# Counts and places moved between two row lists, and row parts between weight units, at the start of an expert stage

## The diff under test

On VectorE alone, the calls of `counts` and `places` go from behind the second list's rows to a place between the rows of the first and the second list. The four `rows_low` calls of the first expert go from behind the gate rows to a place between the low parts of the first and the second weight unit.

```diff
                 picks(0)
                 picks(1)
                 rows_of(0)
+                counts()
+                places()
                 rows_of(1)
...
             def experts():
-                counts()
-                places()
                 low(0)
+                for j in range(4):
+                    rows_low("ahead", 0, j)
                 low(1)
                 gate_rows(3)
-                for j in range(4):
-                    rows_low("ahead", 0, j)
                 low(2)
                 for e in range(E):
                     expert_turn(e // 2, e % 2, e < E - 1, e < E - 1)
```

## The computation

```python
def moe_ffn(x, w_router, e_gate, e_up, e_down):
    logits = jnp.einsum('btd,de->bte', x, w_router, preferred_element_type=jnp.float32)
    top_v, top_i = lax.top_k(logits, TOP_K)
    w = jax.nn.softmax(top_v, axis=-1)
    gates = jnp.sum(jax.nn.one_hot(top_i, N_EXPERTS, dtype=jnp.float32) * w[..., None], axis=-2)
    out = jnp.zeros(x.shape, jnp.float32)
    for e in range(N_EXPERTS):
        out = out + gates[..., e:e + 1] * swiglu(x, e_gate[e], e_up[e], e_down[e]).astype(jnp.float32)
    return out.astype(x.dtype)
```

## Baseline

| what | before |
|---|---|
| time, median of 3 runs | 1722.75 us (1721.08 to 1723.79) |
| profiled execution, its time | 1719.13 us |
| its span | 1717.3 us |
| TensorE matmul busy | 1585.3 us, 92% |
| VectorE busy | 759.7 us, 44% |
| ScalarE busy | 648.9 us, 38% |
| chain that ended last | PE 79%, DVE 12%, ACT 2% |
| low parts of weights on that chain (DVE wl L1962) | 4% |

### Its profile

The page is one execution under the profiler, slowest core; times in us unless marked ns, Lnnn a source line. Parts: engine busy times, 40 slices in busy tenths (PEclk is TensorE's granted clock), DMA queues, the critical chain, the costliest instruction groups (busy, mean ns, idle before and its releaser), DMA issues.

```text
span 1717.3 us, 24109 instructions
## 1 busy us (share of the span) xinstructions
PE 1585.3 (92%) x9625; PEld 1365.1 (79%) x9626; DVE 759.7 (44%) x1111; ACT 648.9 (38%) x879; POOL 451.1 (26%) x353
## 2 busy tenths in 40 slices
PE   6999899999999999999989989999789999999992
PEld 3998668879999999999779866786667888777782
DVE  2206665251222222222540556534787455755753
ACT  4411444352111111111261225624377443745732
POOL 1330235325333333333433113532320110110001
PEclk9999999999999999999999999999999999999996
DMA  9320675104222222222212035320599765885924
GB/s 364 120 81 14 223 254 182 64 29 178 74 73 73 73 73 73 73 73 73 73 60 101 31 111 189 131 98 0 211 353 329 228 216 198 305 284 178 331 80 148
DMA packets 41989, 250.18 MB, mean 146 GB/s; under 512 B 4992, under 2 KB 7168, under 8 KB 15904
## 3 DMA queue, kind: packets, MB, share of 16 engines
q1 hardware_dynamic: 34912, 224.57, 36.7%
q0 software_dynamic: 6256, 21.56, 4.7%
q10 hardware_dynamic: 720, 2.62, 0.4%
HBM read 229.33 MB, written 19.46 MB: 145 GB/s over the span
## 4 chain that ended last, share of the span: by engine, by line
PE 79%; DVE 12%; ACT 2%; issue 2%; DMA 2%; POOL 2%; SPq 0%; DVEq 0%; POOLq 0%; ACTq 0%
PE ps L408 28%; PE ps L833 13%; PE ps L727 8%; PE ps L851 6%; PE ps L694 5%; DVE wl L1962 4%; PE ps L523 3%; PE ps L556 2%; DVE smn L1672 2%; PE ps L567 2%; DVE probs L1688 2%; DMA raw<-stream 1%; PE ps L643 1%; PE ps L421 1%; PE ps L457 1%
## 5 line engine op out<-in xcount | busy, mean ns | idle before, releaser
L1080 POOL TENSOR_TENSOR wl<-raw,wh 128x2048 fp32r<-128x2048 f32 x55 | 254.4, 4635 | 481.9 <-ACT wh L1265 481.9
L833 PE MATMUL ps<-wh,xg 128*128 128x512 f32 x768 | 250.4, 397 | 12.9 <-DVE wl L1962 5.2
L408 PE MATMUL ps<-hn_h,wh 128*128 128x320 f32 x1088 | 250.6, 311 | 9.4 <-ACTq L1466 8.4
L408 PE MATMUL ps<-hn_h,wl 128*128 128x320 f32 x1088 | 247.9, 309 | 0.0
L408 PE MATMUL ps<-hn_l,wh 128*128 128x320 f32 x1088 | 247.7, 309 | 0.0
L408 PEld LDWEIGHTS ps<-hn_h,wh 128*128 128x128 f32 x1088 | 181.3, 188 | 13.0 <-ACTq L1466 11.0
L408 PEld LDWEIGHTS ps<-hn_l,wh 128*128 128x128 f32 x1088 | 181.9, 188 | 0.0
L408 PEld LDWEIGHTS ps<-hn_h,wl 128*128 128x128 f32 x1088 | 181.8, 188 | 0.0
L833 PEld LDWEIGHTS ps<-wh,xg 128*128 128x128 f32 x768 | 146.1, 190 | 44.8 <-issue 9.1
L833 PE MATMUL ps<-wl,xg 128*128 128x512 f32 x384 | 151.0, 393 | 0.0
L1265 ACT CAST wh<-raw 128x2048 fp32r<-128x2048 f32 x59 | 111.0, 1904 | 82.1 <-PE ps L408 47.0
(11 more groups left out here) (272 smaller groups left out, 2922.5 us busy)
## 6 DMA issues: line engine op xcount, KB each, us to landing
raw<-stream SPq DMA_DIRECT2D x155, 1024.0 KB, 5.0
raw_x<-stream SPq DMA_DIRECT2D x48, 1024.0 KB, 6.9
sum_d<-zero POOLq DMA_DIRECT2D x7, 512.0 KB, 5.8
x<-x SPq DMA_DIRECT2D x5, 512.0 KB, 10.2
hn_d<-hrow ACTq DMA_DIRECT2D x5, 512.0 KB, 2.6
eacc<-sum_d SPq DMA_DIRECT2D x5, 512.0 KB, 6.5
y<-x SPq DMA_DIRECT2D x5, 512.0 KB, 2.8
hn_d<-zero POOLq DMA_DIRECT2D x2, 512.0 KB, 10.2
```

Source lines behind the costliest of these rows:

```text
L408: last = mm(o, w_of(hi[sl], k), xp[:, k, xc[0]:xc[1]], start=(k == 0 and hi is wh and xp is hn_h), stop=(k == KC - 1 and hi is wl))
L833: last = mm(bank(b + st, 0, 512), xg[h][:, kk, part, st * 128:(st + 1) * 128], w[:, k * 512:(k + 1) * 512], start=(kk == 0 and i == 0), st ...
L1080: nc.gpsimd.tensor_tensor(wl[s][:, :], raw[s][:, :], wh[s][:, :].bitcast(F32), ALU.subtract).then_inc(wl_ready, 1)
```

## Expected

A chain from VectorE to TensorE was taken to bound the first expert's turn: 1.9 us gained on VectorE, but the fourth unit 2.9 us later, 0.8 us won back, some 2 us lost; forecast 1724.5 us, range 1720.5 to 1728.5.

## Measured

Change in run time: +0.40%.

The changed kernel took 1727.39 us (median of 20 runs, 1717.99 to 1733.54); the kernel before took 1721.24 us in 20 runs beside it (1714.76 to 1724.72). The ratio is 1.0040 (1.0028 to 1.0052): slower by 6.15 us. A second set of 12 runs gave 1726.96 against 1723.77 us, ratio 1.0012 (0.9993 to 1.0032). Ratios and their intervals are taken over all runs; the quotient of the two medians alone is 1.0036 in the first set.

A forecast was written before the change was run, and what follows sets the result against it.

The forecast's parts named there:

- the bank wait: TensorE before its gate rows: the second list's copy frees a bank later, so they begin at about 1227.15, not 1222.21.
- a clock that falls in the wait: TensorE's gate rows and filler: after a new wait of 5.4 us at half clock, adding 2.4 us; row parts from 1238.95.
- First products then start near 1240.8, now warm: TensorE, first expert: products follow the row parts of 1238.95, at full clock; before, they started at 1238.88.
- the 0.8 us wait before the next unit is won back: VectorE after the fourth unit: of that unit's 2.9 us delay, this wait absorbs 0.8 us, leaving some 2 us lost.
- the chain of the prediction: First expert's turn, VectorE to TensorE: late row parts, units and gate copies put the fourth unit at about 1249.2, against 1246.31.
- The other side: First expert: clock does not fall and earlier row parts spare the 3.71 us wait, giving about 1721 us; faster had chance 0.12.
- the 3.71 us wait for ScalarE: VectorE's fourth weight unit at 1246.31 in the kernel before had waited 3.71 us for ScalarE; earlier row parts might spare it.

## Looking back

### Why the prediction had the delay right and its size too small

**The main cause** is a first expert that runs 3.7 to 4.6 us late. The forecast was 1724.5 us, with some 2 us lost; the changed kernel was slower by 6.15 us (0.28% to 0.52%), in a second set of runs by 3.2 us, with an interval that includes zero. VectorE's fourth weight unit began 44.25 and 43.47 us after the copy of the router's logits in two executions, against 39.79 and 39.70 in the kernel before, and TensorE began the expert's last unit 3.7 to 4.6 us later. From the copy to the end the two took 512.8 and 516.6 us (span less the time of the copy), against 510.8 and 509.3. How much of the 6.15 us is this delay is not shown, for later experts change the lead: at the fourth unit of the third expert the changed kernel stood at 129.8 and 133.8 us, the kernel before at 128.5 and 125.9.

**Two delays that only meet in the changed kernel.** The change puts counts and places ahead of VectorE's reading of the second expert's list. The bank of that list then comes free 4.5 us later, TensorE waits for it 4.93 us and then runs the next products, the gate rows, at a lower clock (granted 0.61; 5.88 us, not 3.81); the transposes of the first expert's rows start at 30.1 us, not 25.3. The change also puts the row parts (the low parts of these rows) ahead of the second weight unit, so VectorE stands 8.1 to 8.2 us until the rows come, and then has two units and the gate copies to make, 7.4 us, ahead of the fourth unit: 42 us at the earliest. Each was undone by itself. With counts and places moved alone the transposes were as late (30.05), but the fourth unit came at 38.73 and 40.35. With the row parts moved alone it came at 38.16, and the time ratio was 0.9997 (0.9978 to 1.0015). With both moves kept and only TensorE's wait for that bank lifted, the transposes came at 25.26 and the fourth unit at 37.24. So the traces show that the delay of the first expert needs both. From the copy of the logits to the end, these three kernels took 506.8 to 510.6 us in four executions, less than either execution of the changed one. In the times this is less sharp: counts and places alone measured 1.0023 and 1.0013, the lifted wait 1.0016 (0.9997 to 1.0035), and what these owe to the rest of the run stays open.

**Right: the bank wait.** The prediction said that the copy of the second list frees a bank for which TensorE waits, and that the gate rows would slip from 1222.21 to 1227.15 us in the times of the profile before, which is 20.6 us after the copy of the logits. Measured: 20.11. It added 2.4 us for a clock that falls in the wait; the gate rows took 2.07 us longer. It had the row parts at 32.4; they came at 31.37.

**Wrong: "First products then start near 1240.8, now warm".** That is 34.3 us after the copy of the logits. Measured were 37.34 and 36.08, at a granted clock of 0.50, the lower of its two levels (1.2 GHz). The prediction took the 5.11 us of idle time ahead of TensorE's first product for a wait for row parts alone, as the kernel before shows it. There is a branch too, on the number of the expert's tokens. After TensorE reads that number, a block of 0.02 MB starts to move on the instruction queue. In the kernel before it started at 27.2 and 27.1 or 27.4 us, 1.7 to 2.0 us after the read, and the weight loads began behind it, at 29.6 us. In the changed kernel the number was read at 29.3 and 29.2 us, but the block started at 34.7 and 33.5 us, 5.4 and 4.3 us later: the first of three weight loads had begun at 30.5 and 30.8 us, and in the half microsecond in which the first of these two blocks started they held 96.6% of the DMA engines. With the same read at 29.2 us, the block started at 31.0 us, 1.8 us later, wherever the loads began behind it: with counts and places moved alone (loads from 31.3 and 31.1 us) and with the loads of the changed kernel held back (from 33.9 us). In the seven executions of changed kernels that have this branch, the first product started 1.4 to 1.8 us after the block had landed; in the kernel before it waited longer, for the row parts.

With the loads held back the idle time ahead of the first product was 1.80 us, not 5.32, the product came at 33.76 at full clock and the fourth unit at 41.98, for which the prediction had 42.7. With the branch taken out that idle time was 1.19 us. So the long wait is the branch's, and it is long where the block of code starts behind the loads. The Trainium skill, page "Runtime: NRT & Kernel Launch", section "Instruction fetch mechanics", says that a taken branch to code outside the pages held makes the engine fetch the page by DMA before it goes on. This case's trace agrees: the first product follows the block's landing by 1.4 to 1.8 us in seven executions.

**Wrong: "the 0.8 us wait before the next unit is won back".** The changed kernel shows 0.82 and 0.81 us there, like the kernel before (0.79 and 0.82). There the fourth unit itself had waited for ScalarE's cast (2.13 and 1.44 us), and the cast for the late products of the first unit. So of the first expert's delay nothing came back, and 2 us became 3.7 to 4.6. With the loads held back this step came true: the wait was 0.25 us, and the last unit began 1.6 to 1.7 us later than in the kernel before. So in that kernel's trace the chain of the prediction held; what it had left out is the block of code.

**The other side.** The prediction's way to 1721 us was a clock that does not fall and earlier row parts that spare the 3.71 us wait for ScalarE. The clock did fall, the row parts came later than before (31.37 us, not 30.44), and the wait shrank to 2.13 and 1.44 us but did not vanish.

### What to carry to other kernels

Before work is put into an engine's idle time, look what the next instruction frees: here a 0.2 us copy was all that another engine waited for, and 6.4 us of filling went ahead of it. In an in-order queue, put what waits for other engines behind work that is ready; an early place only helps if its input is early too. A gap ahead of a branch can be two waits that run side by side, and a move that shifts one of them shows the other.

### What the runs showed that was not expected

The same TensorE program stood idle between 1.80 and 5.32 us at the same branch, over seven executions of the kernel before, of the changed one and of its two halves; in the kernel before the row parts fill most of that time. Taking the branch ahead of the first expert away made the gap there 3 to 4 us shorter and the kernel 23 us slower than before (1745.09 against 1721.76), with waits of 5.87 and 7.35 us at the fifth and seventh expert, where the kernel before waits at most 1.5 us. Where code lies seems to be a cost by itself; no run separates it. And TensorE's clock fell in some executions after waits of only 1.8 us and not in others: with counts and places alone, the stretches after the same gap had these clocks (us; busy us of PE, PEld, DVE, ACT and POOL; granted clock, DMA share, GB/s; first and second execution):

```profile
1244.40:1248.00 3.60, 3.55 (x16) 2.96 (x17) 2.98 (x2) 0.53 (x1) 2.99 (x3) 1.00 1.02 415
```
```profile
1244.80:1249.40 4.60, 4.58 (x13) 3.65 (x14) 2.98 (x2) 0.00 (x0) 3.69 (x4) 0.63 1.02 416
```

With the gap the same, the fourth unit moved by 1.6 us, a good part of what the change is about. That may be one reason why the runs of one kernel lie 10 to 17 us apart; it was not tested.
